# Another order of work inside the slots of a cross attention

## The edit

The same instructions are issued in another order, in each of the three engines' lists; no instruction of arithmetic and no DMA is added or left out. TensorE: a slot starts with the scores of the prompt; `s_bcast` of the next sample closes it (that of sample 0 stands before the loop), `s_ctx` comes ahead of the first output product, `ssum` ahead of `s_sel`. ScalarE: `s_ctx` and `inverse` come ahead of the norms' work, `s_exp(it)` and `s_bcast(it + 1)` close the slot. VectorE: the division comes first, then `s_scores(it)`, then `s_sums(it - 1)` and the adds. The norm of block b+2 (`n2`) is begun two slots before block b instead of in its first slot, its root stands in slot (b, 0) instead of (b, 1), and `hmid(b + 2)` is written in three pieces in slots (b, 1), (b, 2), (b, 3) instead of two in (b, 2), (b, 3). The norm `n3` of block b-1 is squared in slots (b, 0) and (b, 1) instead of (b, 2) and (b, 3), and rooted in (b, 2) instead of (b, 3). One wait is added on ScalarE, for `xT` of block 2.

```diff
--- before.py
+++ after.py
@@ -745,30 +745,36 @@
             make_B()
             ssum(0, 3)
             s_q()
+            take(("n2", 2), nring)
+            sums(("n2", 2), sq2, NB, (0, 1))
+            s_bcast(0)
             for b in range(4):
                 for h in range(4):
                     it = 4 * b + h
-                    s_bcast(it)
                     if b + 1 < 4:
                         s2(b + 1, h)
-                    if h < 2 and b + 2 < 4:
-                        if h == 0:
-                            take(("n2", b + 2), nring)
-                        sums(("n2", b + 2), sq2, NB, (2 * h, 2 * h + 1))
                     if it >= 1:
                         s_sums(it - 1)
+                    if h == 0 and b + 2 < 4:
+                        sums(("n2", b + 2), sq2, NB, (2, 3))
+                    if h == 1 and b >= 1:
+                        take(("n3", b - 1), nring)
+                        sums(("n3", b - 1), sq2, NB, (0, 1))
+                    if h == 2 and b >= 1:
+                        sums(("n3", b - 1), sq2, NB, (2, 3))
+                    if h == 3 and b + 3 < 4:
+                        take(("n2", b + 3), nring)
+                        sums(("n2", b + 3), sq2, NB, (0, 1))
+                    if it >= 1:
+                        s_ctx(it - 1)
+                    out(b, 2 * h)
+                    if b + 1 < 4:
+                        ssum(b + 1, h)
                     if it >= 2:
                         s_sel(it - 2)
-                    out(b, 2 * h)
-                    if h >= 2 and b >= 1:
-                        if h == 2:
-                            take(("n3", b - 1), nring)
-                        sums(("n3", b - 1), sq2, NB, (2 * h - 4, 2 * h - 3))
                     out(b, 2 * h + 1)
-                    if it >= 1:
-                        s_ctx(it - 1)
-                    if b + 1 < 4:
-                        ssum(b + 1, h)
+                    if it + 1 < NS:
+                        s_bcast(it + 1)
 
 
             def up(fg, b):
@@ -1127,6 +1133,8 @@
                 if h == 1:
                     sqr2(("n2", 1), NB, (2, 3))
                     root2(1)
+                    a.wait_ge(*S.at("ps_out_dve", ("wo", 5, 3)))
+                    sqr2(("n2", 2), 2 * NB, (0, 1))
                 if h:
                     inverse(0, h - 1)
             for kt in range(8):
@@ -1142,26 +1150,33 @@
                 e.copy(out=qs_bf[:, half * 512:(half + 1) * 512], in_=ps[0:NS, :]).then_inc(*S.inc("ps_out_act", ("qs", half)))
             a.wait_ge(*S.at("gla_p", 0))
             a.wait_ge(*S.at("pool_s", 0))
+            sqr2(("n2", 2), 2 * NB, (2, 3))
+            s_bcast(0)
             for b in range(4):
                 for h in range(4):
                     it = 4 * b + h
-                    if h < 2 and b + 2 < 4:
-                        sqr2(("n2", b + 2), (b + 2) * NB, (2 * h, 2 * h + 1))
-                    if h >= 2 and b >= 1:
-                        a.wait_ge(*S.at("ps_out_dve", ("out", b - 1, 7)))
-                        sqr2(("n3", b - 1), (b - 1) * NB, (2 * h - 4, 2 * h - 3))
-                    s_bcast(it)
                     if b + 1 < 4:
                         exps(b + 1, h)
-                    if h == 1 and b + 2 < 4:
-                        root2(b + 2)
                     if it >= 1:
                         s_ctx(it - 1)
-                    if h == 3 and b >= 1:
-                        root3(b - 1)
                     if b + 1 < 4:
                         inverse(b + 1, h)
+                    if h == 0 and b + 2 < 4:
+                        root2(b + 2)
+                    if h == 0 and b >= 1:
+                        a.wait_ge(*S.at("ps_out_dve", ("out", b - 1, 7)))
+                        sqr2(("n3", b - 1), (b - 1) * NB, (0, 1))
+                    if h == 1 and b >= 1:
+                        sqr2(("n3", b - 1), (b - 1) * NB, (2, 3))
+                    if h == 2 and b >= 1:
+                        root3(b - 1)
+                    if h == 2 and b + 3 < 4:
+                        sqr2(("n2", b + 3), (b + 3) * NB, (0, 1))
+                    if h == 3 and b + 3 < 4:
+                        sqr2(("n2", b + 3), (b + 3) * NB, (2, 3))
                     s_exp(it)
+                    if it + 1 < NS:
+                        s_bcast(it + 1)
 
 
             done = []
@@ -1491,17 +1506,19 @@
             for b in range(4):
                 for hh in range(4):
                     it = 4 * b + hh
-                    if it >= 1:
-                        s_sums(it - 1)
                     if hh == 0:
                         normalise(b, 3)
                     elif b + 1 < 4:
                         normalise(b + 1, hh - 1)
+                    if b + 2 < 4 and hh == 3:
+                        hmid(b + 2, range(6, 8))
+                    s_scores(it)
+                    if it >= 1:
+                        s_sums(it - 1)
                     add_out(b, 2 * hh)
+                    if b + 2 < 4 and hh in (1, 2):
+                        hmid(b + 2, range(3 * hh - 3, 3 * hh))
                     add_out(b, 2 * hh + 1)
-                    s_scores(it)
-                    if b + 2 < 4 and hh >= 2:
-                        hmid(b + 2, range(4 * hh - 8, 4 * hh - 4))
                     if b == 3:
                         hffn(0, range(2 * hh, 2 * hh + 2))
             s_sums(NS - 1)
```

## What the kernel has to compute

```
hm  = rmsnorm(x, norm_mem_g)                       # (b, t, 1024)
qm  = (hm @ w_qm).reshape(b, t, 4, 256)
s   = einsum('bthd,bmhd->bhtm', qm, mem_k) / 16    # 256 memory tokens, 4 heads
p   = softmax(s)
ctx = einsum('bhtm,bmhd->bthd', p, mem_v)
x   = x + ctx @ w_om
hf  = rmsnorm(x, norm_ffn_g)
x   = x + relu(hf @ w_up)**2 @ w_down
```

## The kernel as it stood

| | |
|---|---|
| runs | 1078.1, 1080.49, 1096.05 us; median 1080.49 |
| profiled execution, its own time | 1076.53 us |
| span of its slowest core (core 3) | 1075.0 us; the cores 1069.1 to 1075.0 |
| TensorE matmuls, busy | 933.7 us, 87% |
| VectorE, ScalarE, GpSimd, busy | 519.8, 456.1, 174.7 us |
| the cross attention's loop | 390.95 us (spread of sample 0) to 572.97 us (row sum of sample 15) |

### Profiler output for the unedited kernel

The page is one execution under the profiler, slowest core; times in us unless marked ns, Lnnn a source line. Parts: engine busy times, 40 slices in busy tenths (PEclk is TensorE's granted clock), DMA queues, the critical chain, the costliest instruction groups (busy, mean ns, idle before and its releaser), DMA issues.

```text
span 1075.0 us, 17630 instructions; the slowest of 8 cores (1069.1 to 1075.0 us)
## 1 busy us (share of the span) xinstructions
PE 933.7 (87%) x5911; PEld 540.9 (50%) x5911; DVE 519.8 (48%) x1140; ACT 456.1 (42%) x804; POOL 174.7 (16%) x231
## 2 busy tenths in 40 slices
PE   2468899989896889788878799999999999999982
PEld 1355677767574333333323455555555555555541
DVE  3244446575665436464464407071625343443875
ACT  2254445634353435563536470615252433434142
POOL 2156246545752000000000000000000000000000
PEclk9788899998896989898889899999999999999996
DMA  8658623301108425453656720404040400000068
GB/s 171 159 111 122 162 52 68 139 11 51 60 22 152 89 79 157 118 131 108 174 137 98 138 40 2 79 1 80 1 79 2 79 1 1 2 1 2 1 124 192
DMA packets 31735, 85.78 MB, mean 80 GB/s; under 512 B 4224, under 2 KB 17824, under 8 KB 26656
## 3 DMA queue, kind: packets, MB, share of 16 engines
q0 software_dynamic: 9280, 42.03, 23.0%
q1 hardware_dynamic: 22368, 42.63, 13.1%
HBM read 113.34 MB, written 13.34 MB: 118 GB/s over the span
## 4 chain that ended last, share of the span: by engine, by line
PE 77%; DVE 7%; issue 5%; DMA 4%; ACT 4%; POOL 1%; DVEq 0%; ACTq 0%; POOLq 0%; SPq 0%
PE ps L350 72%; DMA xT<-xp 4%; ACT sq L839 1%; DVE yT L1226 1%; PE ps L644 1%; PE ps L804 1%; DVE junk L1226 1%; POOL rst L1589 1%; DMA mk_p<-stg 1%; DVE hT L1226 1%; ACT ez L839 1%; ACT rst L839 1%; PE ps L686 1%; DVE hm L1226 0%; DVE cum L1246 0%
## 5 line engine op out<-in xcount | busy, mean ns | idle before, releaser
L1538 DVE TENSOR_TENSOR xT<-ps,xT 128x413 f32<-128x413 f32 (+1 forms) x320 | 185.8, 587 | 239.4 <-PE ps L350 206.4
L350 PE MATMUL ps<-a,wdn 128*128 128x413 bf16 (+1 forms) x1280 | 228.8, 340 | 7.4 <-DVE xT L1538 7.4
L350 PE MATMUL ps<-hfT,wup 128*128 128x413 bf16 (+1 forms) x1280 | 228.8, 341 | 6.0 <-DVE hfT L1226 6.0
L350 PEld LDWEIGHTS ps<-a,wdn 128*128 128x128 bf16 x1280 | 125.4, 98 | 108.5 <-issue 10.5
L350 PEld LDWEIGHTS ps<-hfT,wup 128*128 128x128 bf16 x1280 | 125.7, 98 | 107.7 <-issue 10.2
L839 ACT ACTIVATE rr<-ps 128x413 f32<-128x413 f32 (+1 forms) x160 | 82.6, 516 | 215.3 <-PE ps L350 215.3
L839 ACT ACTIVATE a<-rr 128x413 bf16<-128x413 f32 (+1 forms) x160 | 87.8, 549 | 14.9 <-ACT rr L839 0.4
L839 ACT ACTIVATE sq<-xT 128x1024 bf16<-128x1024 f32 (+3 forms) x50 | 62.3, 1285 | 47.3 <-DVE xT L1538 33.6
L350 PE MATMUL ps<-hm,A 128*128 128x512 bf16 x256 | 64.5, 411 | 8.9 <-DVE hm L1226 8.9
L350 PE MATMUL ps<-ex,B 128*128 128x512 bf16 x256 | 64.6, 406 | 4.1 <-DVE ex L1431 4.1
L1438 DVE TENSOR_TENSOR xT<-ps,xT 128x512 f32<-128x512 f32 x32 | 22.1, 691 | 57.2 <-PE ps L350 57.2
(11 more groups left out here) (204 smaller groups left out, 1173.3 us busy)
## 6 DMA issues: line engine op xcount, KB each, us to landing
Kt<-ck SPq DMA_DIRECT2D x16, 1024.0 KB, 6.8
xT<-xp SPq DMA_DIRECT2D x8, 1024.0 KB, 9.0
Vb<-cv POOLq DMA_DIRECT2D x16, 512.0 KB, 6.2
wup<-w_up POOLq DMA_DIRECT2D x8, 1024.0 KB, 10.7
wdn<-w_down POOLq DMA_DIRECT2D x8, 1024.0 KB, 13.1
y_p<-yT SPq DMA_DIRECT2D x8, 826.0 KB, 8.3
wout<-w_out POOLq DMA_DIRECT2D x1, 2048.0 KB, 17.5
xT<-w_km POOLq DMA_DIRECT2D x1, 2048.0 KB, 29.2
```

The costliest lines, as they stand in the source:

```text
L350: i = e.matmul(out, lhsT=lhs[k], rhs=rhs[k], start=k == 0, stop=k == len(lhs) - 1)
L1538: e.tensor_tensor(out=xv, in0=ps[:, 0:n_], in1=xv, op=ALU.add).then_inc(*S.inc("ps_out_dve", ("dn", fg, b, ct)))
```

## Timing with the edit

Run time went down by 3.3%.

The changed kernel takes 1043.43 us in the median of 4 runs (1042.35 to 1046.23); the ratio to the kernel before is 0.9672, with a 95% interval of 0.9635 to 0.9709. The forecast was 1046 us with 1038 to 1060. The ratio stands against the other two, 1078.1 and 1080.49; as a time of before it means 1043.43 / 0.9672 = 1078.8 us. The profiled execution shown here took 1046.23 us, with 1044.7 us as its longest span.

What follows compares the result with a forecast made beforehand. TensorE bounds the kernel (77% of the span), so time comes off only where it idles or runs slowly. 18.8 + 15.1 + 0.4 - 1.2 = 33.1 us off 1076.5 gives 1043.4, stated as 1046 us against the runs' median, range 1038 to 1060.

Steps and rivals of the forecast that it cites:

- 18.8 us were forecast: Slots 0 to 11: saving from norms and hm written early, mainly 8.2 us in slot 4 and 8.7 in slot 8.
- the second rival: Slots 1 to 11: small stalls of 1 us each take 11 of the 18.8 us, giving 1057 us; chance 5%.
- the one of the change that does nothing: Blocks 2 and 3: hm late all the same, slots 4 and 8 keep 16.9 us, giving 1062 us; chance 2%.
- Part 1: Slots 0 to 11: early norms and hm in three pieces end the waits at slots 4 and 8, saving 18.8 us.
- 15.1 us forecast: Block 3, slots 12 to 15: the new order was to shorten a stretch of 43.6 us to 28.55 us.
- the round: Block 3: closed cycle of scores, reciprocal, cx copies, Ebf and qb copies, 5.6 us plus extra; 7.6 us with the squares.
- a term of its own: Block 3: 1.2 us lost to a lowered TensorE clock, from even odds of some 2.3 us; bounds 0 to 5.
- a gap of 2.3 us: Block 3: the only new TensorE idle stretch thought in doubt for a lowered clock behind it, at even odds.
- The rival of a clock that stays low through the block: Block 3: TensorE stays at the lower clock, the block's saving vanishes, giving 1057.5 or 1060 us; chance 8%.
- The rule of the Trainium skill: Block 3: brief, frequent idling while cycling PSUM banks makes the clock swing, ending near 1060 us.
- 0.4 us saved: Behind the loop: the FFN's first product starts 1.4 instead of 2.2 us after the last row sum, net 0.4 us.
- The slower rival: K loads can't keep up with shorter slots; at a landing of 22 us it gives 1096 us; chance 2%.

Runs made afterwards that it cites:

- e3: The change with only the samples' steps and division reordered, norms and hm pieces left in the slots of before; loop 146.0 us, ratio 0.9665 to the kernel before.
- e4: The kernel before with only the norms and hm moved as in the change; loop 167.0 us, ratio 0.9847.
- e8: The changed kernel with ScalarE's squares for n3 ahead of the cx copies in block 3; block 3 26.2 us, loop 145.1 us, no ratio.
- e11: The changed kernel with eight extra matmuls filling TensorE's wait at the start of slot 13; block 3 28.7 us, loop 147.6 us, no ratio.
- e12: The changed kernel with VectorE's scores put back behind the reciprocal and the adds; loop 171.5 us, ratio 0.9907 to the kernel before.
- e9: The changed kernel with each K load issued after the scores of one sample before instead of two; loop 156.8 us, no ratio.

## Review

### Why the prediction was right, and where it missed

**The number: right, and closer than it had earned.** The sum was 33.1 us off the profiled execution, 1043.4 us, raised to 1046 because that execution lay below the other runs. The median of the change is 1043.43, so the unraised number came out to 0.1 us, and that is chance: the profiled execution of the change took 1046.23 us, 30.3 less than that of before, and the ratio gives 35.4 us saved with 31.4 to 39.4 as its interval. The loop is the firmer measure: 33.5 us on core 3, 33.9 in the median of the cores.

**The bound and slots 0 to 11: right in size.** 18.8 us were forecast, 19.2 measured (19.0 on core 3). Slots of 9.48 us instead of 9.55 came on top, slots with a norm piece took 10.51 instead of 10.41. The squares moved ahead of the loop cost nothing, and no small stall came: the second rival falls, as does the one of the change that does nothing.

**Why slots 4 and 8 are free: only half right.** Part 1 gave the gain to the early norms and the three pieces of hm, "for the square sums to be there". e3 does without them and is freed all the same. e4 shows that they would do for the wait for hm and its slow clock if nothing else changed, but not for the 1.37 us for ex in slot 8. The position of hm behind scores that start 2.0 us into slot 3 (407.00 us), not 8.8 as before (429.38), was enough, and I hadn't worked out that case.

**Block 3: right in kind and nearly in size.** 15.1 us forecast; 44.14 - 29.56 = 14.6 measured on core 3. The starts of the scores came 7.5, 8.7 and 6.8 us apart where I had 7.6, 7.6 and 7.0. Slot 13 is 1.1 us longer by TensorE's slow clock and not by the round. The clock had a term of its own in the sum, so what the forecast held for the block is 15.1 - 1.2 = 13.9 us, and 14.6 is 0.7 more than that. The stops of TensorE were mis-sized too: I had 0.7, 2.3, 1.4, 0.6 and 1.05 us, and core 3 shows 0.61, 1.74, none, 0.79 and 0.41. That the squares sit in the round was in the sum; e8 shows it and shows that this part of the change costs 3.4 us of what the rest gives. That is why e3's loop is the shorter one.

**The clock: the line that I drew from the rows was in the wrong place.** I put in doubt only a gap of 2.3 us. The gap was 1.74 us and the clock did fall behind it (granted 0.83 in slot 13), while after 2.52 us in slot 13 of before it didn't. The loss that I put in, 1.2 us, is near the 0.9 us that e11 gives back, but it was half of 2.3 us at even odds for another gap, and that it fits is luck. The rival of a clock that stays low through the block did not come: slots 12, 14 and 15 have 1.00. The rule of the Trainium skill that I had set beside it ("TensorE: Matmul & The Clock Gate", "A second HAM failure mode: psum-queue depth-cycling") would have had these slots swing; this case's trace disagrees for three of the four in the change. In e12 all four slots of the block have a lowered clock (0.84, 0.74, 0.85, 0.78), as by the rule, but there TensorE stands idle for 3.47 us at a time and not briefly and often.

**Behind the loop: not shown.** I had 0.4 us saved. The first product starts 1.85 us after the last row sum (543.69 to 545.54) instead of 2.22, and the rest is lost in the 6 to 9 us by which this part differs between cores.

**The transfers: right that they stay hidden.** K took 4.7 to 9.6 us to land, more than the 7.7 of before at its longest and less than the 12.4 that block 3 leaves. In slot 12 they filled 0.94 of the time and in slot 14 all of it; I had said 0.8. The slower rival needed 19.9 us. e9 shows how near the next limit is: one slot less of lead costs 8.3 us of loop.

One thing in the list of the change isn't a move of its own. On TensorE the spread of sample n+1 at the end of slot n stands between the same neighbours, the block's last product or sum and the next scores, as the spread at the head of slot n+1 did. What changed around it is ScalarE's list, where squares no longer part Ebf from the qb copies.

### What to carry to other kernels

When work of two kinds shares in-order engines, write the small kind's chain as a round (which engine, which operation, behind what) and put its steps first in each list, with everything that isn't in the round after the step that others wait for or beside a longer step of another engine; then look at each remaining operation in the round by itself, as the squares here cost 3.4 us by standing behind the cx copies. A bundled reordering should be split by kind and not only by place: here one half gave 2.5 us more of loop than the whole. And what one list's new order is worth depends on the other lists: with VectorE's scores last and the norms early, the loop takes 171.5 us with the new order of TensorE and ScalarE (e12) and 167.0 with their old one (e4).

### What the runs showed of the hardware

Core 3 of the change: behind 1.74 us of idleness TensorE's granted clock fell (four matmuls of 512 columns in 1.88 us), behind 0.79 and 0.61 us it didn't, nor behind 0.87 us in e11. In the kernel before, core 3, it held behind the 2.52 us of slot 13 and fell behind the 2.5 us of slots 12, 14 and 15. On core 0 of the same execution it fell in slot 13 and held in slot 14, behind the same 2.52 us in each (columns of the table of stretches):

```profile
537.77:547.50 9.73, 7.21 (x34) 2.63 (x33) 5.54 (x22) 2.42 (x6) 0.53 (x1) 0.82 0.63 162
547.50:556.40 8.90, 6.22 (x37) 2.60 (x37) 5.54 (x22) 4.31 (x8) 0.53 (x1) 1.00 0.63 179
```

So the length of the idle stretch alone doesn't decide it. And a fallen clock can cost less than its slow matmuls: filling the gap took 1.5 us of them away (1.88 + 1.72 us against 1.04 + 1.02) and gave back 0.9.
